# Sample retention reads over the full partition height, and the retention tail in two halves

## The chip, the cores and the metric

One core of one Trainium2 chip runs the whole step in one launch. The metric is the device time of that core in microseconds (us). The engines are TensorE (PE in the profile; PEld is its weight load), VectorE (DVE), ScalarE (ACT), GpSimd (POOL) and SyncE (SP); the last issues most of the DMAs. Each engine works its own instruction list in order, and they meet in semaphores (a wait is for a count, an instruction adds to one when it is done).

## The reference

One inference step of a two-layer decoder for a prompt of 256 tokens and 8 samples of one token each (264 columns in all), model width 1024. Layer 0 projects the normalized input once and splits it over two mixers: block-sparse attention (8 heads of 64, the samples reading paged keys and values of 1024 past tokens) and retention (8 heads of 64). Layer 1 is an mLSTM. Each layer ends with a gated feed-forward block. What matters here is layer 0's retention:

```python
def step(S, inp):
    ...
    att = jnp.einsum('bihd,bjhd->bhij', qj, kj) * d_mask
    o = jnp.einsum('bhij,bjhe->bihe', att, vj) + jnp.einsum('bihd,bhde->bihe', qj * d_in, S)
    S = S * g_chunk + jnp.einsum('bjhd,bjhe->bhde', kj * d_out, vj)
    return S, o
...
ob = head_rmsnorm(ob, ret_g) * jax.nn.silu(gb.astype(F32)).reshape(B, T, H_B, DV_B)
mix = jnp.concatenate([oa.reshape(B, T, W_A), ob.reshape(B, T, W_B).astype(x.dtype)], axis=-1)
return mix @ w_out, ka, va, s_new
```

For a sample the sequence has one step, so its output of head h is its query of 64 numbers times its 64x64 state, after the state has been decayed and the new key-value product added. The outputs of prompt and samples are then normalized per head of 64, gated, and go with attention's output into one projection. All outputs (states, keys, values, activations) are returned.

## The kernel before, in words

Activations stand turned, features on the 128 partitions and the 264 columns (256 prompt, 8 sample) along the free axis. A weight unit is 128 output features; a matmul by float32 weights is made of three (high part times high, high times low, low times high), so a unit has 24 matmuls (lines 1659 to 1661). ScalarE copies a unit's weights to their rounded high part (line 670), VectorE or GpSimd subtracts for the low part (lines 1135, 562). Four raw weight tiles and four high and low ones go round as rings.

z0 holds layer 0's projections, four tiles of 128 features per kind: two heads to a tile, head 2c in partitions 0 to 63 and head 2c+1 in 64 to 127. s0 holds the samples' retention states in the same way: four head pairs c, 8 samples b, 64 columns.

After the input projection each engine has a list over the 8 heads, written out by hand. PE's list is at lines 1892 to 1952: for each h scores, transposes and products of attention (attn_s, attn_p, attn_pv) and of prompt retention (ret_s, ret_pv, three matmuls each at lines 1825 to 1827 by causal_pv), the samples' state update (state_update, line 1870), and from h = 3 a value round (v_round, line 1761): 8 matmuls of 8 softmax columns against a value page of 128 tokens by 512. There are eight rounds, each for two pages of four samples; the pages' homes are tiles that are free by then, and SP issues their DMAs (v_pair, line 353) when the last reader is done. The pages of round 7 go where prompt attention's and retention's values stood, so SP waits for the last attn_pv and the last ret_pv (line 403) before it issues them.

ret_o(q, c) reads the samples' retention: for half q of the partitions, pair c and each sample, one matmul of 64x64 state against one query column, into bank 4 (line 1881). q = 0 stands at the end of head 7's turn, q = 1 at the end of the turn after it. VectorE copies the result into z0 (line 1326), and ScalarE the prompt's last outputs (ob_out(3), line 817).

The tail from there, by engine:
- ScalarE: one Square over four tiles, 1056 columns (line 860), attention's last output (attn_out(3), line 806), the high parts of weight units 28 and 29, a table load (line 683, in rsqrt_seed), logarithm and exponential over 1056 columns as the seed of an inverse square root (lines 685, 688), high parts of units 30 and 31, then the high parts of the four result tiles (mix_hi, line 872), of the sample attention (line 874) and the retention state's eviction (line 876). Each rsqrt_seed asks for its function table by an explicit preload.
- PE: the squares summed per head by a matmul with a block matrix of ones (ret_squares, line 1890), v_round(6), the prompt's new retention state (ret_state, line 1860, 32 matmul records into bank 0), v_round(7), then 8 small matmuls that gather the samples' attention output (samp_o, line 1950), then the output projection's unit 28 (bank 0 again, so it waits for line 876 too).
- VectorE: attn_lo(3) (line 1280), the four variances (line 1331), three Newton steps over 1056 columns (newton, lines 1148 to 1150), four gains (line 1336, which also wait for GpSimd's gating, line 558), four low parts (mix_lo, line 1340), the mask of the value products to each sample's own head after all 32 v_used (line 1345), the last low part (line 1348), the low part of unit 30.

bones is a constant 128x128 matrix with ones where row and column are in the same half of the partitions; its columns 0 and 64 are the masks of the two halves. kdec and ovv were both the tile tok_kb: the masked value products overwrite the decayed keys that ret_state reads.

## Time and profile before

| what | us |
| --- | --- |
| three runs | 868.81, 874.41, 872.5 |
| median of these | 872.5 |
| the profiled execution | 871.14 |
| its span, first to last instruction | 869.3 |
| PE busy | 807.8 |
| VectorE busy | 579.0 |
| ScalarE busy | 428.1 |
| GpSimd busy | 248.2 |
| mean granted PE clock | 0.957 |

The profile is of one execution; times in it are us from the first instruction. A matmul in float32 leaves two records. Matmuls overlap, so a busy PE is not PE at its peak. A window's granted clock is a share of 2.4 GHz: 1.00 is that level, 0.50 is 1.2 GHz, and values between are windows with both. The chain that ended last is followed backwards from the last instruction, at each step to what released it.

### The profile page before, as it was taken

What the parts mean: (1) busy time and instruction counts of PE and PEld (TensorE: products, weight loads), DVE (VectorE), ACT (ScalarE), POOL (GpSimd) and SP (SyncE); (2) the same over time, 40 slices, a digit from 0 to 9 for tenths busy, and PEclk for the clock granted to TensorE, in tenths of its full rate; (3) what the DMA queues carried; (4) which work ended last, traced back from release to release, by engine and by line L of the source; (5) the groups of instructions that cost most, each with busy time, mean ns of one, the idle gap of its engine ahead of it and who ended that gap; (6) DMA issues with size and microseconds to landing.
All of it is one profiled execution on the core that took longest, in us unless ns stands there. A gap on an engine that the chain in (4) does not pass through costs nothing.

```text
span 869.3 us, 17049 instructions
## 1 busy us (share of the span) xinstructions
PE 807.8 (93%) x6176; PEld 743.1 (85%) x6176; DVE 579.0 (67%) x920; ACT 428.1 (49%) x732; POOL 248.2 (29%) x239
## 2 busy tenths in 40 slices
PE   6899693999889999999999999799999999999997
PEld 4888582746589999999999999786688999999996
DVE  4149897351357988886557656669686888886553
ACT  5434243244536655555546333757365655555443
POOL 3795870130303332221110000353332323222010
PEclk9999996898889999999999999999899999999997
DMA  9689878575484665545557667216619655644531
GB/s 296 196 273 334 283 226 268 170 245 168 152 241 147 195 193 187 168 134 161 178 160 207 184 181 216 97 45 174 195 27 290 192 168 175 191 151 133 181 122 51
DMA packets 158806, 159.84 MB, mean 184 GB/s; under 512 B 14912, under 2 KB 140492, under 8 KB 158734
## 3 DMA queue, kind: packets, MB, share of 16 engines
q1 hardware_dynamic: 155200, 156.31, 57.5%
q10 hardware_dynamic: 3070, 2.16, 0.8%
q8 instruction: 34, 0.56, 0.3%
q0 software_dynamic: 480, 0.63, 0.2%
q14 instruction: 22, 0.18, 0.1%
HBM read 150.76 MB, written 8.50 MB: 183 GB/s over the span
## 4 chain that ended last, share of the span: by engine, by line
PE 79%; DVE 7%; issue 4%; ACT 4%; DMA 2%; POOL 2%; SPq 1%; ACTq 0%; DVEq 0%; POOLq 0%
PE bank L1659 22%; PE bank L1660 21%; PE bank L1661 21%; PE bank L1761 1%; DMA kv<-in_cache_k 1%; POOL w_lo L511 1%; ACT w_hi L670 1%; PE bank L1881 1%; PE bank L1825 1%; DVE w_lo L1135 1%; DVE sc_all L1195 1%; PE bank L2061 1%; PE bank L2108 1%; DMA w_raw<-in_ffn_w 1%; PE bank L1827 1%
## 5 line engine op out<-in xcount | busy, mean ns | idle before, releaser
L670 ACT ACTIVATE w_hi<-w_raw 128x1024 fp32r<-128x1024 f32 (+2 forms) x230 | 227.7, 992 | 232.1 <-PE bank L1661 222.8
L1135 DVE TENSOR_TENSOR w_lo<-w_raw,w_hi 128x1024 fp32r<-128x1024 f32 (+2 forms) x203 | 243.5, 1202 | 86.6 <-ACT w_hi L670 86.4
L1659 PE MATMUL bank<-actB_hi,w_hi 128*128 128x264 f32 x704 | 201.1, 286 | 1.5 <-DVE actB_lo L1141 1.5
L1660 PE MATMUL bank<-actB_lo,w_hi 128*128 128x264 f32 x704 | 200.0, 284 | 0.0
L1661 PE MATMUL bank<-actB_hi,w_lo 128*128 128x264 f32 x704 | 199.8, 284 | 0.0
L1659 PE MATMUL bank<-actA_hi,w_hi 128*128 128x264 f32 x624 | 187.9, 301 | 4.0 <-DVE w_lo L1135 1.0
L1660 PE MATMUL bank<-actA_lo,w_hi 128*128 128x264 f32 x624 | 182.0, 292 | 0.0
L1661 PE MATMUL bank<-actA_hi,w_lo 128*128 128x264 f32 x624 | 181.7, 291 | 0.0
L1659 PEld LDWEIGHTS bank<-actB_hi,w_hi 128*128 128x128 f32 x704 | 133.1, 189 | 2.2 <-DVE actB_lo L1141 2.0
L1660 PEld LDWEIGHTS bank<-actB_lo,w_hi 128*128 128x128 f32 x704 | 133.1, 189 | 0.1
L1661 PEld LDWEIGHTS bank<-actB_hi,w_lo 128*128 128x128 f32 x704 | 132.5, 188 | 0.0
L1659 PEld LDWEIGHTS bank<-actA_hi,w_hi 128*128 128x128 f32 x624 | 122.9, 197 | 10.1 <-issue 5.3
L1660 PEld LDWEIGHTS bank<-actA_lo,w_hi 128*128 128x128 f32 x624 | 123.2, 197 | 0.3
L1661 PEld LDWEIGHTS bank<-actA_hi,w_lo 128*128 128x128 f32 x624 | 122.3, 196 | 0.0
L1659 PE MATMUL bank<-hff_hi,w_hi 128*128 128x264 f32 x352 | 100.3, 285 | 0.0
L1661 PE MATMUL bank<-hff_hi,w_lo 128*128 128x264 f32 x352 | 99.9, 284 | 0.0
L1660 PE MATMUL bank<-hff_lo,w_hi 128*128 128x264 f32 x352 | 99.9, 284 | 0.0
L582 POOL TENSOR_TENSOR ffg<-ffg,fft 128x264 f32<-128x264 f32 x44 | 56.6, 1285 | 113.5 <-ACT fft L910 110.4
L504 POOL TENSOR_TENSOR sq<-sq 128x264 f32<-128x264 f32 x27 | 27.1, 1004 | 165.2 <-ACT sq L679 164.5
L1661 PEld LDWEIGHTS bank<-hff_hi,w_lo 128*128 128x128 f32 x352 | 66.4, 189 | 0.0
L1660 PEld LDWEIGHTS bank<-hff_lo,w_hi 128*128 128x128 f32 x352 | 66.2, 188 | 0.0
L1659 PEld LDWEIGHTS bank<-hff_hi,w_hi 128*128 128x128 f32 x352 | 66.1, 188 | 0.0
(375 smaller groups left out, 1120.2 us busy)
## 6 DMA issues: line engine op xcount, KB each, us to landing
w_raw<-in_ffn_w SPq DMA_DIRECT2D x44, 1024.0 KB, 5.3
kv<-in_cache_k SPq DMA_DIRECT2D x64, 256.0 KB, 4.1
w_raw<-in_c_w_in SPq DMA_DIRECT2D x16, 1024.0 KB, 5.6
w_raw<-in_ab_w_in SPq DMA_DIRECT2D x13, 1024.0 KB, 7.5
w_raw<-in_ffn_w SPq DMA_DIRECT2D x16, 768.0 KB, 4.5
w_raw<-in_ffn_w SPq DMA_DIRECT2D x16, 640.0 KB, 4.2
w_raw<-in_cache_v SPq DMA_DIRECT2D x16, 256.0 KB, 3.9
kv<-in_cache_v SPq DMA_DIRECT2D x16, 256.0 KB, 4.1
```

Source lines behind the costliest of these rows:

```text
L504: G.tensor_tensor(sq[:, 0, :], sq[:, 0, :], sq[:, k, :], ALU.add).then_inc(sem("sq_added"), 1)
L511: G.tensor_tensor(wlo[u % RING][:], raw[u // 2 % RING][:, :, first_col(u):first_col(u) + P], whi[u % RING][:].bitcast(F32), ALU.subtract). ...
L582: G.tensor_tensor(ffg[s][:], ffg[s][:], fft[s][:], ALU.mult).then_inc(sem("gated"), 1)
L670: A(whi[u % RING][:, 0:nk, :], raw[pair_of(u) % RING][:, 0:nk, first_col(u):first_col(u) + P], ACT.Copy).then_inc(sem("hi_ready"), 1)
L1135: V.tensor_tensor(wlo[u % RING][:, 0:nk, :], raw[pair_of(u) % RING][:, 0:nk, first_col(u):first_col(u) + P], whi[u % RING][:, 0:nk, :].bit ...
L1195: V.tensor_reduce(sc_all[:, 2 * ((j - 1) % 4):2 * ((j - 1) % 4) + 2, (j - 1) // 4, :], kv[(j - 1) % KRING][:].rearrange("p t (h d) -> p t ...
L1659: M(bank[b][:, 0:T], hi[:, k, :], src[0][:, k0 + k, :], start=first and k == 0, stop=False)
L1660: M(bank[b][:, 0:T], hi[:, k, :], src[1][:, k0 + k, :], start=False, stop=False)
L1661: ins = M(bank[b][:, 0:T], lo[:, k, :], src[0][:, k0 + k, :], start=False, stop=last and k == nk - 1)
L1761: ins = M(v_out(g, s), pts[:, page, 8 * b:8 * b + 8], v_home[n][s][:, t, :], start=False, stop=page == NPAGE - 1)
L1825: M(out[:, 0:128], v0, p[:, 0:128], start=True, stop=True)
L1827: return M(out[:, 128:256], v1, p[:, 256:384], start=False, stop=True)
```

## The change

- A new tile qm of 128 x 4 x 8 x 2. VectorE fills it before the first attention maximum: the samples' queries times the mask of one half in column 0, of the other in column 1. These two instructions count on the semaphore that the decayed keys count on.
- ret_o(c) is one matmul per sample over all 128 partitions: the 128x64 state of both heads against the two masked columns, so that each head's output is a column of its own in partitions 0 to 63. Pairs 0 and 1 are read in head 7's turn, 2 and 3 in the turn after. Each pair waits for its own state update. VectorE's copies take every second column.
- The tail's Square, seeds, Newton steps and gains run over two tiles at a time. The table for logarithm and exponential is asked for right after the Squares, and again in each of the two rsqrt_seed calls. Unit 29's high part moves behind the seeds, to those of 30 and 31.
- VectorE's mask of the value products (and its wait for all 32 of them) moves from behind mix_lo to between the two halves. Its tile ovv is tok_ka instead of tok_kb.
- PE does v_round(7) before ret_state.
- Layer 1's waits on head_sq count one more, since that semaphore now gets two counts in layer 0 (left out below).

```diff
--- before.py
+++ after.py
@@ -183,6 +183,7 @@
                 kv += [sbuf(su, f"kv{i}", [P, 2, 512]) for i in (4, 5)]
             s0 = sbuf(st, "s0", [P, 4, NB, DA])
             sm = sbuf(st, "sm", [P, 80])
+            qm = sbuf(st, "qm", [P, 4, NB, 2])
             pts = sbuf(st, "pts", [P, NPAGE, 64])
             rst = sbuf(st, "rst", [64, 512])
             dgs = sbuf(st, "dgs", [NB, NB, H])
@@ -190,7 +191,7 @@
             pg = sbuf(st, "pg", [1, NB * NPAGE], I32)
         zf = z0[:, :, :].rearrange("p a b -> p (a b)")
         kdec = tok["kb"]
-        ovv = tok["kb"]
+        ovv = tok["ka"]
         prd = rst[0:NB, :]
         sqf = sq[:, :, :].rearrange("p a b -> p (a b)")
         prow = [zf[0:32, 8 * T:8 * T + PAST], sqf[0:32, 0:PAST]]
@@ -857,13 +858,15 @@
             ob_out(3)
             act.wait_ge(sem("ob_sample"), 2)
             act.wait_ge(sem("ob_prompt"), 4)
-            A(z0[:, 0:4, :], z0[:, 8:12, :], ACT.Square).then_inc(sem("head_sq"), 1)
+            for a in (0, 2):
+                A(z0[:, a:a + 2, :], z0[:, 8 + a:10 + a, :], ACT.Square).then_inc(sem("head_sq"), 1)
+            act.preload_act_table_set("natural_log_exp_and_others")
             attn_out(3)
             act.wait_ge(sem("v_used"), 16)
-            for n in range(2):
-                split_hi(U_OUT0 + n)
-            rsqrt_seed("ret", 4, z0[:, 4:8, :], z0[:, 12:16, :], z0[:, 20:24, :])
-            for n in (2, 3):
+            split_hi(U_OUT0)
+            for a in (0, 2):
+                rsqrt_seed("ret", a + 2, z0[:, 4 + a:6 + a, :], z0[:, 12 + a:14 + a, :], z0[:, 20 + a:22 + a, :])
+            for n in (1, 2, 3):
                 split_hi(U_OUT0 + n)
 
             act.wait_ge(sem("v_used"), 24)
@@ -1144,7 +1147,7 @@
 
             def newton(name, n, v, t, y):
 
-                dve.wait_ge(sem(f"{name}_seed"), n)
+                dve.wait_ge(sem(f"{name}_seed"), n if name != "ret" else n // 2)
                 step(V.scalar_tensor_tensor(t, y, -0.5, y, ALU.mult, ALU.mult))
                 step(V.tensor_tensor(t, t, v, ALU.mult))
                 step(V.scalar_tensor_tensor(y, t, 1.5, y, ALU.add, ALU.mult))
@@ -1256,6 +1259,9 @@
                     k_step(j)
             samp_norm(0)
             dve.wait_ge(sem("roped"), 16)
+            for q in range(2):
+                V.tensor_scalar(qm[:, :, :, q], z0[:, TILE0["qb"]:TILE0["qb"] + 4, TP:T], bones[:, 64 * q:64 * q + 1], None, ALU.mult
+                                ).then_inc(sem("k_decayed"), 1)
 
             def attn_max(h):
                 s = h % 2
@@ -1321,29 +1327,34 @@
             ret_weights(H - 2)
             ret_weights(H - 1)
 
-            dve.wait_ge(sem("ret_o"), 2)
+            dve.wait_ge(sem("ret_o"), 4)
             for q in range(2):
                 V.tensor_copy(z0[64 * q:64 * q + 64, 8:12, TP:T],
-                              bank[4][64 * q:64 * q + 64, 0:32].rearrange("p (c b) -> p c b", c=4)).then_inc(sem("ob_sample"), 1)
+                              bank[4][0:64, 0:64].rearrange("p (c b q) -> p c b q", c=4, q=2)[:, :, :, q]).then_inc(sem("ob_sample"), 1)
             attn_lo(3)
+
+            def ret_scale(a):
+                newton("ret", a + 2, z0[:, 4 + a:6 + a, :], z0[:, a:a + 2, :], z0[:, 20 + a:22 + a, :])
+                dve.wait_ge(sem("mix_gated"), 2)
+                for c in range(a, a + 2):
+                    V.scalar_tensor_tensor(z0[:, c, :], z0[:, 24 + c, :], gains[:, G_RET + c:G_RET + c + 1], z0[:, 20 + c, :],
+                                           ALU.mult, ALU.mult).then_inc(sem("ret_mix"), 1)
+
             for c in range(4):
                 dve.wait_ge(sem("ret_ss"), c + 1)
                 V.tensor_scalar(z0[:, 4 + c, :], bank[SQ_BANK[c]][:, 0:T], 1.0 / DA, EPS, ALU.mult, ALU.add).then_inc(sem("ret_var"), 1)
             dve.wait_ge(sem("ret_var"), 4)
-            newton("ret", 1, z0[:, 4:8, :], z0[:, 0:4, :], z0[:, 20:24, :])
-            dve.wait_ge(sem("mix_gated"), 2)
-            for c in range(4):
-                V.scalar_tensor_tensor(z0[:, c, :], z0[:, 24 + c, :], gains[:, G_RET + c:G_RET + c + 1], z0[:, 20 + c, :],
-                                       ALU.mult, ALU.mult).then_inc(sem("ret_mix"), 1)
+            ret_scale(0)
+            dve.wait_ge(sem("v_used"), 32)
+            for t in range(2):
+                V.tensor_tensor(ovv[:, t, :].rearrange("p (h d) -> p h d", h=H), bank[(7, 3)[t]][:, :].rearrange("p (h d) -> p h d", h=H),
+                                cst[:, C_HMASK:C_HMASK + 8].unsqueeze(2).to_broadcast([P, H, DA]), ALU.mult).then_inc(sem("samp_own"), 1)
+            ret_scale(2)
             for c in range(4):
                 dve.wait_ge(sem("mix_hi"), c + 1)
                 V.tensor_tensor(actA[1][:, 4 + c, :], z0[:, c, :], actA[0][:, 4 + c, :].bitcast(F32), ALU.subtract
                                 ).then_inc(sem("mix_lo"), 1)
 
-            dve.wait_ge(sem("v_used"), 32)
-            for t in range(2):
-                V.tensor_tensor(ovv[:, t, :].rearrange("p (h d) -> p h d", h=H), bank[(7, 3)[t]][:, :].rearrange("p (h d) -> p h d", h=H),
-                                cst[:, C_HMASK:C_HMASK + 8].unsqueeze(2).to_broadcast([P, H, DA]), ALU.mult).then_inc(sem("samp_own"), 1)
             dve.wait_ge(sem("mix_hi"), 5)
             V.tensor_tensor(actA[1][:, 0:4, TP:T], bank[4][:, 0:32].rearrange("p (c b) -> p c b", c=4),
                             actA[0][:, 0:4, TP:T].bitcast(F32), ALU.subtract).then_inc(sem("mix_lo"), 1)
@@ -1854,7 +1865,7 @@
 
             def ret_state():
                 claim(0, "ob_prompt", 5)
-                pe.wait_ge(sem("k_decayed"), 2)
+                pe.wait_ge(sem("k_decayed"), 4)
                 for h in range(H):
                     for t in range(2):
                         ins = M(bank[0][0:64, DA * h:DA * h + DA], kdec[:, t, DA * h:DA * h + DA],
@@ -1870,22 +1881,19 @@
                 M(bank[3][r:r + 64, :], tks["kb"][:, DA * h:DA * h + DA], vdg[h % 2].rearrange("p b e -> p (b e)"),
                   start=True, stop=True).then_inc(sem("kv_outer"), 1)
 
-            def ret_o(q, c):
+            def ret_o(c):
 
                 if c == 0:
-                    pe.wait_ge(sem("s_new"), 4)
-                    if q == 0:
-                        claim(4, "ob_sample", 2)
-                r = slice(64 * q, 64 * q + 64)
+                    pe.wait_ge(sem("k_decayed"), 2)
+                    claim(4, "ob_sample", 2)
+                pe.wait_ge(sem("s_new"), c + 1)
                 for b in range(NB):
-                    ins = M(bank[4][r, 8 * c + b:8 * c + b + 1], s0[r, c, b, :], zt("qb", c)[r, TP + b:TP + b + 1],
-                            start=True, stop=True)
-                if c == 3:
-                    ins.then_inc(sem("ret_o"), 1)
+                    ins = M(bank[4][0:64, 16 * c + 2 * b:16 * c + 2 * b + 2], s0[:, c, b, :], qm[:, c, b, :], start=True, stop=True)
+                ins.then_inc(sem("ret_o"), 1)
 
             def ret_squares(c):
 
-                pe.wait_ge(sem("head_sq"), 1)
+                pe.wait_ge(sem("head_sq"), c // 2 + 1)
                 claim(SQ_BANK[c], "ret_var", c + 1)
                 M(bank[SQ_BANK[c]][:, 0:T], bones, z0[:, c, :], start=True, stop=True).then_inc(sem("ret_ss"), 1)
 
@@ -1932,8 +1940,8 @@
                 if h >= 3:
                     v_round(h - 3)
                 if h >= 7:
-                    for c in range(4):
-                        ret_o(h - 7, c)
+                    for c in range(2 * h - 14, 2 * h - 12):
+                        ret_o(c)
             ret_pv(H - 2)
             ret_pv(H - 1)
             attn_pv(H - 1)
@@ -1941,8 +1949,8 @@
             for c in range(4):
                 ret_squares(c)
             v_round(6)
+            v_round(7)
             ret_state()
-            v_round(7)
             claim(4, "mix_lo", 5)
             pe.wait_ge(sem("samp_own"), 2)
             for t in range(2):
...
```

## Rows read from the trace of the kernel before

**Rows 1.** The page: the chain that ended last, by engine.
```profile
PE 79%; DVE 7%; issue 4%; ACT 4%; DMA 2%; POOL 2%; SPq 1%; ACTq 0%; DVEq 0%; POOLq 0%
```

**Rows 2.** The chain in order of time, 209 to 247 us: start, us, what.
```profile
209.29 4.91 PE bank L1881 x64
214.19 0.62 PE bank L1825 x2
...
219.10 1.83 PE bank L1761 x16
220.93 3.82 PE bank L1881 x64
...
226.21 0.39 ACT z L817
...
228.04 1.89 ACT w_hi L670 x2
...
229.95 1.28 ACT L683
...
231.24 1.09 ACT z L685
...
233.56 1.40 DVE z L1148
...
237.56 1.71 DVE z L1336 x4
239.26 1.38 DVE actA_lo L1340 x4
240.64 1.21 DVE tok_kb L1345 x2
...
241.99 3.19 PE bank L1950 x16
...
246.12 0.56 PE bank L1659
```

**Rows 3.** PE in order of time: start, us, line, tile, idle before.
```profile
180.43 3.14 PE L1761 MATMUL bank<-w_raw,pts 128*8 128x512 f32 x16
...
232.07 2.08 PE L1860 MATMUL bank<-tok_vb,tok_kb 128*64 128x64 f32 x32
236.80 0.60 PE L1761 MATMUL bank<-v_head,pts 128*8 128x512 f32 x2 [2.65 <-DMA z<-in_cache_v]
```

**Rows 4.** VectorE in order of time: start, us, line, tile, idle before.
```profile
224.79 0.41 DVE L1326 COPY z<-bank 64x32 f32<-64x32 f32 x2 [5.09 <-PE bank L1881]
...
229.01 1.77 DVE L1331 TENSOR_SCALAR z<-bank 128x264 f32<-128x264 f32 x4 [0.51 <-PE bank L1890]
```

**Rows 5.** The chain in order of time, at 144 and at 190 us.
```profile
144.56 0.48 DVE smx L1265
...
190.59 0.36 PE bank L1825 x2
```

**Rows 6.** Windows: length, busy time of five engines, granted PE clock, DMA.
```profile
211.50:212.50 1.00, 1.00 (x14) 1.00 (x14) 0.00 (x0) 0.00 (x0) 0.00 (x0) 0.59 0.00 0
212.50:218.00 5.50, 5.50 (x32) 4.49 (x32) 0.00 (x0) 2.27 (x3) 0.00 (x0) 0.50 0.01 3
...
225.50:227.30 1.80, 1.80 (x11) 1.55 (x8) 0.00 (x0) 1.00 (x2) 0.57 (x1) 0.50 0.00 0
234.10:236.80 2.70, 0.05 (x1) 0.03 (x1) 2.63 (x3) 1.24 (x2) 0.00 (x0) 1.00 0.98 327
...
238.80:242.00 3.20, 0.01 (x1) 0.05 (x1) 3.04 (x8) 0.92 (x3) 0.00 (x0) 1.00 1.10 345
242.00:245.20 3.20, 3.16 (x16) 3.07 (x16) 0.00 (x0) 0.00 (x1) 0.00 (x0) 0.56 1.25 281
246.10:249.10 3.00, 2.98 (x13) 3.00 (x14) 1.78 (x2) 0.00 (x0) 0.00 (x0) 0.50 1.04 340
```

**Rows 7.** What the DMA queue of SP waited for, 184 to 252 us.
```profile
SPq L350 <- PE bank L1827: 20.3, 1, 20.3
```

More of the change, by code:

```diff
@@ L2094, in head_squares @@
             def head_squares(h):
-                pe.wait_ge(sem("head_sq"), h + 2)
+                pe.wait_ge(sem("head_sq"), h + 3)
                 return M(bank[7][0:H, 256:512], sel[:, H - 1 - h:2 * H - 1 - h], z1[:, h, 0:TP], start=False, stop=h == H - 1,
@@ L2156, in _ @@
             claim(4, "h1_var", 1)
-            pe.wait_ge(sem("head_sq"), H + 2)
+            pe.wait_ge(sem("head_sq"), H + 3)
             for h in range(H):
```

## The prediction

> **What bounds the kernel now.** I read the chain that ended last first: 79% of the span is TensorE (PE) and 7% VectorE [rows 1]. So a saving counts only where it lies on that chain. Followed in order of time, the chain runs on PE without a gap from 209.29 to 226.19 us, through both runs of the sample retention reads (L1881: 4.91 us and 3.82 us), then leaves PE: ScalarE's copy L817 to 226.60, squares, table load, seed, three VectorE Newton steps, gain, split, own-value mask, the 16 gather matmuls L1950, ScalarE's eviction L876, and PE's first output-projection matmul at 246.12 [rows 2]. I call the end of L817 (226.60) T; the tail from T to 246.12 is 19.5 us. After it the chain is PE alone for some 200 us, so what is gained up to that point is kept. Second came the windows by stage, for the granted clock and third PE's order of time and the waits of SP's DMA queue, for what is late next; their rows are named where they are used.
>
> **The reads.** Before: 4 pairs x 8 samples x 2 halves = 64 matmuls, 128 records (an fp32 matmul leaves two), 4.91 + 3.82 = 8.73 us, all on the chain. After: one matmul per pair and sample, 128 rows by 64 columns against two masked columns: 32 matmuls, 64 records. The nearest row of that shape is L1860, 128x64 weights against 64 columns: 2.08 us for 32 records including the tail of the last one, about 60 ns each [rows 3]; the second run of L1881 gives 3.82/64 = 60 ns, the first, mostly at half clock, 77 ns. So 64 x 60 ns = 3.8 us, and the term is 8.73 - 3.8 = **-4.9 us** (bounds 64 x 57 to 64 x 77 ns: -5.1 to -3.8). The new wait for each pair's state is met long before: VectorE's last update comes in head 6's turn, the first read in head 7's.
>
> **The masks.** Two VectorE multiplies of 128x32 before the first attention maximum. No such operation stands here; two copies of 64x32 took 0.41 us together [rows 4]. VectorE leads the chain there (L1265, attention's mask addition [rows 5]), and behind the masks in its queue stands attn_max(0), for which ScalarE's first exponential waits. I take **+0.4**; the bounds are 0 (covered by PE's units 24 to 27) and 0.4.
>
> **The clock in that stretch.** The reads are narrow, and after 2.3 us of the first run the granted clock falls: 0.59 in 211.5 to 212.5, 0.50 (1.2 GHz) to 218; it falls again at the end of the second run and stands at 0.50 from 225.5 to 227.3 [rows 6]. What follows pays: the first piece of a retention product takes 0.62 us instead of 0.36 [rows 5]. By that ratio the 4.9 us from 214.19 to the value round at 219.10 would be 2.8 at full speed, of which I count 2.0, since the clock is back before its end; the last attention product, at half clock too, would be some 0.4 shorter. Each run now lasts 1.9 us, shorter than the 2.3 after which the clock fell. But it is followed by only some microseconds of other work, and I cannot tell whether that holds the clock. Bounds 0 and -2.4; I take the middle, **-1.2**.
>
> **The tail.** All times from T. Squares in halves let PE start 0.4 us earlier, but the explicit table load (1.28 us, the length of L683's [rows 2]) now stands before the last attention copy, and VectorE's attn_lo(3), ahead of the variances in its queue, waits for that copy: variances from 3.4 rather than 2.4. Each of the two seeds issues its own table load too. ScalarE's queue after T: squares 1.2, load 1.3, copy 0.4, one weight split 0.95 (two took 1.89), load 1.3, logarithm and exponential 0.65 each (1.09 at 1056 columns; a fixed part stays when they are halved): first seed at 6.5; load and the same pair again: second seed at 9.1. The first half's Newton steps and gains are done at 9.6. All this is earlier than what comes next, and so costs nothing:
>
> The new wait. VectorE now waits for all 32 value products *before* the second half's Newton steps. Behind that wait stand the second ret_scale, all mix_lo, and the split of weight unit 30; ScalarE's last two mix_hi and PE's output projection wait for those. The last value round needs pages whose DMAs the SP queue issues only after the last attention product (it waited 20.3 us for it [rows 7]); PE started that round at 236.80, released by this DMA, 10.2 after T [rows 3]. The issue follows PE's work, so it moves with T and 10.2 stays. From there: value round 1.9 (1.83 at 219.10 [rows 2]) to 12.1; own-value masks 1.2 to 1.3, to 13.4; three Newton steps over 528 columns: from 233.56 to 237.56 three took 4.0 us at 1056, 1.33 each; an operation of 264 takes 0.44 (1.77/4 [rows 4]); linearly 0.74, so 2.2 to 15.6; two gains at 1.71/4 each to 16.5; four splits 1.4 to 17.9; last split (half of 0.41, by the copies) and hand-over 0.45 to 18.4. PE's own path: ret_state, which used to fill the wait for the DMA, now stands behind the round: 2.1 to 14.2, gather 3.2 to 17.4, and 0.95 from its end to the first output matmul (245.18 to 246.12): 18.4. So the halves do not save the 6 us that they take out of the queue; 18.4 against 19.5, -1.1.
>
> With ret_state's 2.1 us gone from the gap, PE idles 2.65 + 2.1 = 4.8 us before the value round. In the rows the clock stayed at 1.00 through the idle 2.7 us from 234.1 and through the round, but after 3.2 idle us (238.8 to 242.0) the gather ran at a mean of 0.56 [rows 6]. A value round mostly at half clock (the one at 180.43) took 3.1 us [rows 3], +1.2, and the tail is then 19.6: a gain gone. The Trainium skill ("TensorE: Matmul & The Clock Gate", section "HAM oscillation — how this bites in real kernels") has the same rule, that a PE that waits for a DMA between bursts starts the next burst at half clock; the trace agrees for the 3.2 us gap (0.56) and not for the 2.65 us one (1.00). By that rule the tail gives +0.1, without it -1.1.
>
> In return PE is busy from the round up to about 1 us before the output projection, whose first 13 records now run at 0.50 and take 3.0 us, 1.5 more than at full speed [rows 6]. Bounds of the tail: -2.6 (full clock throughout: 18.4, and 1.5 saved) to +1.7 (round and ret_state both at half, 3.4 us each: PE's path 21.2). I take -1.1, plus half of the round's loss (0.6), plus 0.5 for a ret_state partly at half clock, less half of the start's gain (0.7): **-0.7**.
>
> **Sum.** -4.9 + 0.4 - 1.2 - 0.7 = -6.4. Against the profiled execution's own 871.14 us (span 869.3 and 1.8 around it) that is 864.7. The median of the three runs, 872.5, stands 1.4 higher; I go halfway and forecast **865.4 us**. All bounds together: -5.1 - 2.4 - 2.6 + 0 = -10.1 and -3.8 + 0 + 1.7 + 0.4 = -1.7, with the same 0.7 added: 861.7 to 870.1.
>
> **Rivals.**
> 1. *The clock never falls* between the reads and the output projection, or falls only in the idle gap. For: runs of 1.9 us are shorter than any after which it fell. Against: the value round at 180.43 also ran mostly at half clock (3.14 us), with no narrow read near [rows 3]. Every clock term at its good end: -4.9 + 0.4 - 2.4 - 2.6 = -9.5, 862.3 us.
> 2. *The tail turns over*: the long idle before the value round puts round and ret_state at half clock and the clock still falls after each run of reads. -4.9 + 0.4 + 0 + 1.7 = -2.8, 869.0 us. For: the 3.2 us gap; against: the round itself is dense work.
> 3. *The transfer is not moved by T*: if the value pages land when they did, at 236.8, the tail ends 8.2 later at 245.0, 1.1 before the old 246.12, and the shorter reads only lengthen the idle time: -1.1 + 0.4, 871.1 with the 0.7. Against: the queue's 20.3 us wait ends on the PE product, not on traffic.
> 4. *Slower: the wide read is priced by the array it fills.* If a record with 128 rows costs what one of L1950 costs (128x128 weights against 4 columns: 3.19/16 = 199 ns, mostly at half clock [rows 2]) the reads take 12.8 us, +4.0 instead of -4.9; with the rest (no clock gain) 4.0 + 0.4 - 0.7 = +3.7, 875.5 us. It turns slower from 8.73/64 = 136 ns a record. Against: L1860 at 60 ns.
>
> **Chances.** Forecast 0.55, rival 1 0.20, rival 2 0.15, rival 3 0.04, rival 4 0.06. Range 861.5 to 870.0: it takes in rivals 1 and 2 and leaves out 3 and 4. One per cent, 8.7 us, is about what a measurement of this kernel tells from no change (its three runs spread over 5.6 us). Faster by more than 1% (below 863.8) is rival 1 and little else: 0.20. Slower by more than 1% needs rival 4 at its dear end: 0.03. Within 1%: 0.77.
>
> **What would show it.** Right: 64 records of the read line in two runs of 1.9 us; the SP queue's value issue some 6 us earlier; PE's last round again released by that DMA, about 10 us after L817's successor; VectorE idle before the own-value masks for about 2.5 us, released by PE; output projection starting near 240. Wrong: reads over 100 ns a record; the own-value masks not waiting (then the halves gain more than I say); the output projection starting less than 3 us earlier; or a clock column that is 1.00 from 209 to 227 at the new times, which is rival 1.

## The result and the profile after

| | before | after |
| --- | --- | --- |
| first measurement, median of 9 and 9 runs | 870.59 | 857.7 |
| lowest and highest | 866.67, 875.0 | 856.66, 865.89 |
| the profiled execution, its span | 871.14, 869.3 | 862.78, 861.0 |

The ratio is 0.9878 with a 95% interval of 0.9848 to 0.9908. The forecast of 865.4 us and its range were too high: 12.9 us went, where the sum had 6.4. The nine runs of the changed kernel fall into two groups, four from 862.78 to 865.89 and five from 856.66 to 857.7. The granted clock parts them: 0.957 to 0.961 over the whole run in the four, 0.967 to 0.971 in the five.

The page of the changed kernel, its chain by engine, answers to [rows 1]; it is still TensorE's:

```profile
PE 78%; DVE 7%; issue 4%; ACT 3%; DMA 3%; POOL 2%; SPq 1%; ACTq 0%; DVEq 0%; POOLq 0%
```

The chain in order of time, 213 to 246 us (start, us, what; the lines stand 1 to 11 later than before), answers to [rows 2]:

```profile
214.05 1.78 PE bank L1891 x29
...
216.99 0.36 PE bank L1836 x2
...
220.47 1.96 PE bank L1891 x32
...
224.24 0.33 SPq L354
...
227.86 5.82 DMA z<-in_cache_v
...
233.82 3.71 PE bank L1772 x16
237.56 1.29 DVE tok_ka L1350 x2
...
243.41 0.39 PE bank L1670
```

The reads (L1891) are two runs of 32 records, 1.9 and 2.0 us, 61 ns a record; the first run's last records stand between those of the next operation. The retention product between them takes 0.36 us and not 0.62. Then the chain leaves the engines: after the last attention product SP issues the value pages (L354), their transfer takes until 233.69, the last value round (L1772) 3.71 us, and only then come VectorE's own-value masks (L1350). The chain of before, in the execution shown ahead, had none of this; it ran through ScalarE's and VectorE's own work. ScalarE's copy L818 ended at 223.83, which is T here.

TensorE in order of time answers to [rows 3] (start, us, line, tile, idle before):

```profile
233.82 1.03 PE L1772 MATMUL bank<-v_head,pts 128*8 128x512 f32 x2 [5.32 <-DMA z<-in_cache_v]
...
237.35 2.19 PE L1871 MATMUL bank<-tok_vb,tok_kb 128*64 128x64 f32 x32
239.47 1.95 PE L1958 MATMUL bank<-cst,tok_ka 128*128 128x4 f32 x16
243.41 0.39 PE L1670 MATMUL bank<-actA_hi,w_hi 128*128 128x264 f32 x1 [2.00 <-DVE actA_lo L1359]
```

After 5.32 us of waiting a record of the round takes 1.03 us; before, after 2.65 us, 0.60 [rows 3].

Windows of the changed kernel answer to [rows 6] (length, busy time of five engines, granted clock, DMA); the last three are late in the step:

```profile
176.00:190.00 14.00, 14.00 (x53) 5.61 (x52) 4.54 (x11) 5.15 (x19) 4.05 (x5) 0.51 0.65 205
205.00:228.00 23.00, 22.45 (x213) 13.65 (x212) 4.20 (x14) 12.35 (x25) 2.54 (x2) 1.00 0.44 144
230.00:238.00 8.00, 4.18 (x25) 1.13 (x26) 3.47 (x6) 6.40 (x9) 2.60 (x2) 0.57 1.06 356
...
243.40:246.40 3.00, 2.99 (x17) 2.99 (x18) 2.22 (x2) 0.00 (x0) 0.00 (x0) 0.67 1.07 349
...
560.00:575.00 15.00, 13.30 (x97) 11.58 (x95) 6.29 (x10) 9.87 (x18) 14.79 (x7) 1.00 0.00 1
610.00:625.00 15.00, 13.07 (x101) 10.07 (x100) 12.05 (x18) 5.89 (x16) 5.26 (x3) 1.00 0.70 211
655.00:670.00 15.00, 13.44 (x104) 12.66 (x103) 12.86 (x27) 10.58 (x17) 4.38 (x9) 1.00 0.73 231
```

Windows of the kernel before at the first and the last three places:

```profile
180.00:185.00 5.00, 5.00 (x33) 1.73 (x25) 2.12 (x6) 2.10 (x8) 1.64 (x2) 0.66 0.97 325
...
566.00:571.00 5.00, 5.00 (x28) 4.80 (x26) 3.27 (x5) 2.53 (x5) 4.92 (x3) 0.66 0.02 3
617.00:625.00 8.00, 7.23 (x25) 4.46 (x25) 3.73 (x6) 0.89 (x4) 0.77 (x1) 0.57 0.72 221
665.00:670.00 5.00, 5.00 (x25) 4.60 (x26) 3.14 (x6) 4.18 (x6) 0.90 (x5) 0.66 1.04 319
```

The window 205 to 228 is the clock's share of the gain: full from before the reads to after them, where it fell twice before. The last three windows are a gain in code that the change does not touch: before, they held some 13.7 us at half clock (an estimate from their granted clocks), after, none. Cutting both spans at the same three events shows where the 8.3 us between the profiled executions went:

| stretch | before | after | difference |
| --- | --- | --- | --- |
| start to the first read | 209.29 | 214.05 | +4.8 |
| first read to T | 17.31 | 9.78 | -7.5 |
| T to the output projection's first matmul | 19.52 | 19.58 | +0.1 |
| from there to the end of the span | 623.2 | 617.6 | -5.6 |

Of the +4.8, 0.9 are there before the first instruction that the change adds; 0.3 are the masks (chain at 145.45, two of them); some 3.5 arise at 176 to 190 us, where the granted clock is 0.51 in this execution and fell only from 180 to 185 in the one before.

The mean clock of the projection's first 3 us (0.67, and 0.50 before [rows 6]) is not a gain: half clock begins there later and lasts as long. The first 24 records of the projection take 4.71 us after and 4.56 before.

### The profile page after: what moved, and what is told of

The parts are those of the page before. It is cut to its first block, busy times and chain, and to the rows that moved or that the text cites. A ratio compares the mean times of both kernels' runs of the same rounds, so it can differ in the third digit from the quotient of the medians.

```text
span 861.0 us, 16931 instructions
## 1 busy us (share of the span) xinstructions
PE 799.4 (93%) x6112; PEld 732.1 (85%) x6112; DVE 580.7 (67%) x925; ACT 430.8 (50%) x737; POOL 248.2 (29%) x239
## 4 chain that ended last, share of the span: by engine, by line
PE 78%; DVE 7%; issue 4%; ACT 3%; DMA 3%; POOL 2%; SPq 1%; ACTq 0%; DVEq 0%; POOLq 0%
PE bank L1670 22%; PE bank L1671 21%; PE bank L1672 21%; PE bank L1772 2%; DMA kv<-in_cache_k 1%; POOL w_lo L512 1%; DVE sc_all L1198 1%; DVE w_lo L1138 1%; PE bank L1836 1%; PE bank L2069 1%; ACT w_hi L671 1%; PE bank L2116 1%; DMA z<-in_cache_v 1%; DMA w_raw<-in_ffn_w 1%; DMA z<-in_x_sample 1%
```

## The experiments

The theory: the change is worth the reads (-4.8) and the half clock that they caused (-2.7), its tail is worth nothing, because the last round after the longer wait runs at half clock, and what lies beyond is the clock falling at other places of an execution, which, by this theory, has nothing to do with the change. Rivals: the tail's halves bring a gain of their own; or the fewer falls late in the step belong to the change. Tails are from the end of ScalarE's copy (T) to the first matmul of the output projection.

**The changed kernel again, and the one before again.**

> The changed kernel itself, profiled once more. Theory A (reads -4.8 us and the following stretch at full clock -2.4, tail 0; all the rest is where the granted clock falls, which differs between executions of one kernel): the ratio is near 0.988 again, the reads take 1.9 us twice, the tail from the last prompt retention copy to the output projection takes 18 to 20 us, and the half-clock stretches stand at other places than in the first profile (not both a long one at 176 to 190 us and none from 560 to 670). Theory B (the tail in halves shortens the kernel by itself): the tail takes under 18 us here, and the first profile was an unlucky one.

> The kernel of before, profiled once more. Theory A: the half-clock stretches beside the reads (211 to 219 and 225 to 229 us) come again, because the reads cause them; those at 566 to 571, 617 to 625 and 665 to 670 us may be absent or moved, because nothing near them is fixed. Rival (each half-clock stretch belongs to its place in the program): all of them come again at the same instructions, and then the 6.7 us that the changed kernel saved after 560 us need a cause in the change.

The changed kernel had a median of 862.41 (8 runs, 855.98 to 866.37), the one before 869.57 (25 runs, 863.18 to 876.53): ratio 0.992, interval 0.9888 to 0.9953. That is -7.2 us and not -12.9, with the same instructions. Its 855.98 came at a granted clock of 0.967, its 866.37 at 0.951. The profile repeats the stretch of the change: clock 1.00 from 205 to 228, a tail of 18.9 us, 618.2 us from there to the end. It does not repeat the rest: the clock was down at 615 to 620, where the first execution had it full:

```profile
205.00:228.00 23.00, 22.45 (x210) 14.04 (x213) 4.16 (x13) 11.70 (x24) 2.43 (x1) 1.00 0.49 153
615.00:620.00 5.00, 5.00 (x23) 2.40 (x21) 1.96 (x3) 0.92 (x5) 1.10 (x1) 0.66 0.79 235
```

The kernel before, profiled again (871.53), had half clock beside its reads again (215 to 223 and 225 to 229; one microsecond of each below), a tail of 19.3 and 622.1 us after it, and full clock at 566, where its first profile had it down:

```profile
216.00:217.00 1.00, 1.00 (x5) 0.67 (x4) 0.00 (x0) 0.99 (x2) 0.00 (x0) 0.50 0.00 0
...
226.00:227.00 1.00, 1.00 (x10) 1.00 (x10) 0.29 (x2) 0.00 (x0) 0.00 (x0) 0.50 0.00 0
```

So the fall beside the narrow reads goes with the kernel; the others differ between executions of one kernel. From the first read to T (by PE's order of time) it takes 9.84 or 9.85 us in all eleven profiles with the new reads, and 17.4, 17.4 and 18.0 in the three with the old ones. What it is in the new reads that keeps the clock up, the shorter run, the full height or the second column, was not tested apart. Nor does the fall come at a fixed point of the old reads: in the first profile it came 2.3 us into them, in the second about 1.4 us after the end of their first run, which ran at full clock throughout.

This second profile of before also has what the change was held to bring: its last value round waited 4.05 us for the pages, ran at half clock (3.70 us) and released the own-value masks. So the late round is no mark of the change alone.

**The reads alone** (with their masks; tail as before) and **the tail alone** (reads as before):

```diff
-                    for c in range(4):
-                        ret_o(h - 7, c)
+                    for c in range(2 * h - 14, 2 * h - 12):
+                        ret_o(c)
```

> The full-height reads and their masks alone, with the old tail. Theory A: nearly the whole gain, 6 to 8 us off (ratio 0.991 to 0.993 of before if the clock elsewhere is as before, within 2 us of the changed kernel), reads 1.9 us twice, the work between them at full clock. Theory B: only 4 to 5 us off, with the changed kernel 4 us or more faster than this one.

> The tail in two halves with masks between and ret_state behind the last value round, with the old half-height reads. Theory A: within 2 us of before, tail 18.5 to 20 us, the last value round released by its DMA about 10 us after the last prompt retention copy and mostly at half clock (3 to 3.7 us). Theory B: 3 to 6 us faster than before.

The reads alone: 864.48 (12 runs), ratio 0.9925, interval 0.9895 to 0.9954; tail 19.5, and no half clock beside the reads:

```profile
205.00:225.00 20.00, 19.01 (x184) 11.89 (x176) 3.89 (x11) 10.92 (x21) 3.44 (x2) 1.00 0.38 128
```

The tail alone: 871.36 (12 runs), ratio 1.0031, interval 1.0006 to 1.0055, so rather dearer than cheaper; its tail took 19.7 us. Its round waits and pays as in the full change, and ret_state pays too (2.98 and not 2.08):

```profile
236.03 1.03 PE L1768 MATMUL bank<-v_head,pts 128*8 128x512 f32 x2 [4.87 <-DMA z<-in_cache_v]
...
239.56 2.98 PE L1867 MATMUL bank<-tok_vb,tok_kb 128*64 128x64 f32 x32
```

The gain is that of the reads. Their median is 2.1 us above that of the full change, which the two intervals do not part; a small gain of the tail beside the new reads is neither shown nor ruled out. The reads alone kept all three late falls (623.0 us after the projection's start).

**The wait for the pages taken away**: round 7's pages go into the raw tiles of an earlier round, which are free early; two weight loads stand behind.

```diff
-                  head_pairs + [tok["va"], as_pair(zf[:, 16 * T:16 * T + 1024])]]
+                  raw_pairs[4:8]]
...
-            v_pair(7, 0, ("attn_pv", H), ("ret_pv", H))
...
+            for s in range(4):
+                v_pair(7, s, ("v_used", 5 + s))
+            out0_raw(2, 30)
+            out0_raw(3, 32)
```

> The changed kernel, but the last value round's pages go to the two raw weight tiles that round 1 has left, so that their DMAs start some 20 us before the round, and the last two output weight loads wait for the last round instead. Theory A (the DMA of these pages, and PE's idle time before it, hold the new tail): no idle PE before the last round, the round at full clock (1.9 us), the tail from the last prompt retention copy to the output projection 15 to 16.5 us instead of 19 to 19.6, and the kernel 3 to 4 us faster than the changed one. Rival (VectorE's and ScalarE's own chain in halves holds the tail): tail over 18.5 us, same time as the changed one.

859.01 (6 runs), ratio 0.9858, interval 0.981 to 0.9906. The round runs at full clock right behind round 6, and the tail is 17.1 us, where the two profiles of the changed kernel have 19.6 and 18.9: about 2 less, and short of the 15 to 16.5 expected. TensorE of this run:

```profile
225.38 1.90 PE L1770 MATMUL bank<-w_raw,pts 128*8 128x512 f32 x16
...
237.96 0.59 PE L1668 MATMUL bank<-actA_hi,w_hi 128*128 128x264 f32 x1 [4.03 <-DVE actA_lo L1357]
```

Its VectorE in the same stretch:

```profile
231.78 2.24 DVE L1149 SCALAR_TENSOR_TENSOR z<-z 128x528 f32<-128x528 f32 x1
234.05 0.71 DVE L1150 TENSOR_TENSOR z<-z 128x528 f32<-128x528 f32 x1
```

And its GpSimd:

```profile
231.09 2.37 POOL L561 TENSOR_TENSOR w_lo<-w_raw,w_hi 128x1024 fp32r<-128x1024 f32 x1 [3.75 <-ACT w_hi L669]
```

The next limit is ScalarE's and VectorE's own chain, with one Newton step of 2.24 us instead of 0.71 beside GpSimd's subtraction. And TensorE, idle for 4.03 us, starts the output projection at half clock; its first 24 records take 5.65 us and not 4.71.

**ret_state back in the gap**, ahead of round 7:

```diff
-            v_round(7)
             ret_state()
+            v_round(7)
```

> The changed kernel with ret_state put back before the last value round, into PE's wait for the pages. Theory A: the pages land when they did, about 10 us after the last prompt retention copy; VectorE still waits for the round; the tail is at most 1.5 us shorter (only if the round runs at full clock), the time within 2 us of the changed kernel. Rival (ret_state behind the round is what ate the halves' gain): tail 17 us or less.

863.86 (10 runs), ratio 0.9927, interval 0.9896 to 0.9957; tail 18.5. The wait is 2.40 us, shorter than the 2.65 after which the round ran at full clock before, and the round runs at half clock all the same:

```profile
232.10 1.03 PE L1772 MATMUL bank<-v_head,pts 128*8 128x512 f32 x2 [2.40 <-DMA z<-in_cache_v]
```

Three more profiles show this round: the second one of before, the reads alone, and the masks last again (below):

```profile
239.43 1.03 PE L1761 MATMUL bank<-v_head,pts 128*8 128x512 f32 x2 [4.05 <-DMA z<-in_cache_v]
231.21 1.03 PE L1765 MATMUL bank<-v_head,pts 128*8 128x512 f32 x2 [2.66 <-DMA z<-in_cache_v]
225.06 0.60 PE L1772 MATMUL bank<-v_head,pts 128*8 128x512 f32 x2 [4.35 <-DMA z<-in_cache_v]
```

The round begins at half clock after 2.40, 2.66 and 4.05 us and at full clock after 2.65 and 4.35 (the last falls to half within the round). So the length of the wait alone does not decide, in either direction; what does stays open. **Dense work in the gap** instead: five matmuls of 512 columns into a free bank, read by nobody.

```diff
             v_round(6)
+            pe.wait_ge(sem("attn_lo"), 4)
+            for n in range(5):
+                M(bank[0][:, :], ones[:], cst[:, 0:512], start=True, stop=True)
             v_round(7)
```

> The changed kernel with five float32 matmuls of ones, 512 columns each (about 4.3 us), put into PE's idle time before the last value round; their result is overwritten. Theory A (the round runs at half clock because PE idles before it): the round takes 1.9 us instead of 3.7, the own-value masks come 1.8 us earlier after the round's start, the tail is 17 to 18 us. Rival (the round is slow for another reason, its operands or the DMA traffic beside it): it still takes 3 us or more, tail unchanged.

860.52 (6 runs), ratio 0.9874, interval 0.9827 to 0.992. TensorE in order of time:

```profile
228.89 4.56 PE L1954 MATMUL bank<-cst,ones 128*128 128x512 f32 x10
233.83 0.60 PE L1772 MATMUL bank<-v_head,pts 128*8 128x512 f32 x2 [0.38 <-DMA z<-in_cache_v]
...
237.67 1.95 PE L1961 MATMUL bank<-cst,tok_ka 128*128 128x4 f32 x16
241.72 0.59 PE L1670 MATMUL bank<-actA_hi,w_hi 128*128 128x264 f32 x1 [2.10 <-DVE actA_lo L1359]
```

Its windows:

```profile
230.00:238.00 8.00, 7.62 (x60) 3.83 (x58) 5.11 (x9) 6.83 (x10) 3.08 (x2) 1.00 1.06 364
241.70:244.70 3.00, 2.98 (x13) 2.98 (x14) 2.24 (x2) 0.00 (x0) 0.00 (x0) 0.50 0.84 210
```

The round begins 9.5 us after T, in the two profiles of the changed kernel 10.0 and 9.6; the wait for the pages is filled, the clock stays at 1.00 and the tail is 17.4: about the two microseconds that the round had lost. The projection's start, at 0.50, does not take this back: its first 24 records take 4.61 us (4.71 in the changed kernel). In this profile, then, the half-clock round is what had eaten the tail's gain. This execution also had 623.4 us from the projection to the end, with all three late falls, and so had the one before it (623.8). Both hold the change's reads and its tail in halves; the late falls are not something that it always does away with.

**The masks last again**, behind the second half and the splits, halves kept (the block of two mask instructions moves behind the mix_lo loop).

> The changed kernel with the own-value masks, and their wait for the last value round, back behind the splits. Theory A: the halves then run early, VectorE idles before the masks, and the gather comes later; the tail is 18 to 20 us, no gain and no loss beyond 1.5 us, because the pages' landing and the round stand in front of both orders. Rival (the masks' place between the halves is what costs): 2 us or more faster than the changed kernel.

863.11 (10 runs), ratio 0.9925, interval 0.9889 to 0.9962. Its tail was 22.1 us (T at 216.04), over the 18 to 20 expected:

```profile
226.47 2.77 DVE z L1152
...
232.28 1.21 DVE tok_ka L1356 x2
...
233.62 3.56 PE bank L1958 x16
...
238.13 0.56 PE bank L1670
```

The masks come 16.2 us after T instead of 13.7, and the gather behind them runs at half clock (3.56 and not 1.95). One Newton step takes 2.77 us beside GpSimd's subtraction, too. In this one profile the place between the halves has the shorter tail; the median is that of the changed kernel within the scatter. This execution began its reads at 206.2 us, 7.8 earlier than the first one of the changed kernel: its own time does not show the longer tail, and it shows how far single executions part before the change's place.

**What hides behind the round: the two further table loads**, left out of the changed kernel, and then of the one with early pages as well:

```diff
-                act.preload_act_table_set("natural_log_exp_and_others")
+                if name != "ret":
+                    act.preload_act_table_set("natural_log_exp_and_others")
```

> The changed kernel without the two table loads of its two retention seeds (the set is loaded once, before the last attention output). If the tail is set by TensorE's half-clock round and the wait for its pages, as I hold, the loads lie beside that: the tail from the last retention copy to the first output-projection matmul stays within 0.5 us of 19.6 us, and the time is that of the changed kernel, 856 to 866 us. If ScalarE's chain sets the tail already, the tail falls by up to 2.6 us, to 17 us.

> Pages of round 7 early, and the two table loads left out. In the run with the pages early the chain lay on ScalarE and VectorE, with two loads of 1.28 us in it. Theory: the tail falls from 17.1 to 14.5 us and the time by up to 2.6 us, to a median of 854 to 860 us. Rival: VectorE's first Newton step of the second half, 2.24 us instead of 0.71, or the splits take the place of the loads, and the tail stays over 16 us.

On the changed kernel: 860.79 (4 runs), ratio 0.991, interval 0.987 to 0.995, tail 18.6 us. This lies between the expectations, but at the end of "hidden": from the masks to the projection it took 5.86 us, as after (5.85), the masks still waited for the round, and the second profile of the changed kernel, with the loads, had 18.9. On the kernel with early pages: 859.13 (4 runs), ratio 0.9882, interval 0.9854 to 0.9911, tail 17.4 where 14.5 was hoped for. The rival was right; the steps that start earlier now meet GpSimd's subtractions. VectorE of that run:

```profile
225.15 1.44 DVE L1150 SCALAR_TENSOR_TENSOR z<-z 128x528 f32<-128x528 f32 x1 [0.78 <-ACT z L688]
...
227.36 2.83 DVE L1152 SCALAR_TENSOR_TENSOR z<-z 128x528 f32<-128x528 f32 x1
```

Its GpSimd:

```profile
223.64 2.38 POOL L561 TENSOR_TENSOR w_lo<-w_raw,w_hi 128x1024 fp32r<-128x1024 f32 x1 [1.50 <-ACT w_hi L669]
227.27 2.35 POOL L561 TENSOR_TENSOR w_lo<-w_raw,w_hi 128x1024 fp32r<-128x1024 f32 x1 [1.25 <-ACT w_hi L669]
```

**Dense work on top of both** (early pages, one load), before and behind the sample's gather:

```diff
             claim(4, "mix_lo", 5)
+            for n in range(2):
+                M(bank[4][:, :], ones[:], cst[:, 0:512], start=True, stop=True)
             pe.wait_ge(sem("samp_own"), 2)
...
             ins.then_inc(sem("samp_o"), 1)
+            for n in range(4):
+                M(bank[7][:, :], ones[:], cst[:, 0:512], start=True, stop=True)
```

> The same with six matmuls of 512 columns, whose result nobody reads, on TensorE's idle time around the sample's output (two before, four behind). Theory: as TensorE has then no long wait before the output projection, this begins at full clock (0.22 us a matmul) and not at half (0.42), and its first 14 matmuls gain 2.5 to 3.5 us: a median of 852 to 857 us and a ratio of 0.980 to 0.986, under both kernels. Rival: the clock falls before or after all the same, and the time is that of the run without them within 1 us.

862.46 (4 runs), ratio 0.9919, interval 0.9898 to 0.994, tail 21.0: a miss for theory and rival. The two in front did not hold the clock over the 2.49 us of waiting that were left, the gather took 3.37 us, and the four behind, at half clock, 5.59 us: the projection's operand was ready at 234.81, its first matmul ran at 238.61. From there it did run at full clock: 24 records in 3.47 us.

```profile
233.59 5.59 PE L1963 MATMUL bank<-cst,ones 128*128 128x512 f32 x8
```

With four in front and two behind:

> The run before with its six extra matmuls divided otherwise: four before the sample's output, in the wait in which TensorE's clock fell, and two behind it. Theory: a matmul takes 0.99 us at full clock, so the four end before the sample's masks do and delay nothing; the clock does not fall before the sample's output (1.9 us and not 3.4), the two end before the projection's operand is ready, and the output projection begins 17 to 18 us after the last retention copy at full clock: a median of 853 to 858 us. Rival: the clock falls in this stretch all the same, or the extra work is paid for by a fall at another place, and the median stays at 858 to 863 us.

860.92 (6 runs, 851.23 to 863.88), ratio 0.9875, interval 0.9827 to 0.9923. In its place it does what was expected:

```profile
232.84 3.70 PE L1955 MATMUL bank<-cst,ones 128*128 128x512 f32 x8
237.32 1.95 PE L1959 MATMUL bank<-cst,tok_ka 128*128 128x4 f32 x16 [0.78 <-DVE tok_ka L1349]
...
241.82 0.39 PE L1669 MATMUL bank<-actA_hi,w_hi 128*128 128x264 f32 x1 [0.73 <-DVE actA_lo L1358]
```

The clock stays at 1.00 from 191 us to 610, the tail is 17.3 us and the projection starts at full speed (24 records in 3.17 us). From T to the end of these 24 records it is 20.5 us, against 24.3 and 23.6 in the two profiles of the changed kernel. But the median is not under the other kernels by more than the runs scatter: the profiled execution had half clock from 177 to 191, and at 610 and 658. Its 851.23, at a granted clock of 0.979, is the shortest run of all. Against the kernel before, this one and the one with early pages are each faster by their intervals; that either beats the changed kernel is not shown.

## Why the prediction was wrong, point by point

| step | forecast | in the profiled execution |
| --- | --- | --- |
| reads | -4.9 | -4.8 |
| masks | +0.4 | +0.3 |
| clock in that stretch | -1.2 | -2.7 (first read to T, -7.5, less the reads) |
| tail, T to the projection's first matmul | 0.0 (-1.1 + 0.6 + 0.5) | +0.1 |
| projection's start | -0.7 | +0.2 (its first 24 records) |
| everything else | 0 | +4.5 before it, -5.8 behind it |

Two steps failed: the clock term, at less than half of its size, and "everything else", which was put at nothing. The forecast of 865.4 is 7.7 above the first measurement and 3.0 above the second.

- **The reads and the masks** were right in mechanism and size. A wide read with its two columns takes 61 ns a record, as the old read with one column (60) and L1860 with 64 columns (60); neither the rows nor these columns set the price, and rival 4 falls. The round began 10.0 us after T, so rival 3 falls too.
- **The clock in that stretch** was mis-sized: -1.2 where -2.7 came, beyond even the better bound of -2.4. I took the middle between "falls as before" and "does not fall". It did not fall at all, in any of the eleven profiles with the new reads. That is the first half of rival 1; the middle was the value with the least behind it, since the rows gave only the two ends.
- **The tail** to the first matmul came out right, in part by luck. Seed, gains and transfer came as worked out: the first half's Newton steps began 6.7 us after T (6.5 forecast), its gains were done at 9.8 (9.6), the round began at 10.0 (10.2), and SP's wait for the last product fell from 20.3 [rows 7] to 12.9 us:

```profile
SPq L351 <- PE bank L1838: 12.9, 1, 12.9
```

  But I counted half of the round's loss at half clock (0.6) and 0.5 for a ret_state partly at half clock. The round lost 1.8 (3.71 us and not 1.9), ret_state ran at full clock beside the chain (2.19), and the rest of the path was 0.6 shorter than forecast. These errors cancel; the case worked out beside it, 19.6 us, is met (19.58) with a round counted at 3.1 that took 3.71. The 0.7 to be won at the projection's start did not come: PE still waited 2.00 us before it, and half clock began later and lasted as long. The Trainium skill's rule ("TensorE: Matmul & The Clock Gate", section "HAM oscillation — how this bites in real kernels") that I had weighed half holds for the 5.32 us wait, and in the second profile of before for its 4.05. The run with ret_state in the gap shows the same after 2.40 us, so the 2.65 us row that had spoken against it was no safe witness. Behind 4.35 us (the masks last) the rule does not hold: that round began at full clock.
- **"What is gained up to that point is kept"** is the other step that failed, and by the most. It took the rest of the kernel for constant. It is not: from the projection's start to the end it took 617.6 to 623.8 us over fourteen profiled executions, and the first read of the changed instructions began anywhere from 206.2 to 214.7 us in the eleven that have them. Half-clock stretches come and go there without any edit near. Two executions that hold the change's reads and its halves had 623.4 and 623.8, and the one before 623.2 and 622.1; so no profile shows this as an effect of the change. The prediction's own sign, a projection starting less than 3 us earlier, came for this reason: 243.41 is 2.7 before 246.12, and 7.5 counted from the first read.

With the measured terms the change is worth -4.8 + 0.3 - 2.7 + 0.1 = -7.1 us up to the projection's first matmul. The second measurement gave -7.2, the first -12.9, with five runs in a row at a granted clock of 0.967 and more. Taken together, 17 runs of the changed kernel have a mean of 861.0 and 74 of the one before 869.6, a difference of 8.6 +/- 1.9 (95%, from the scatter of the runs): the 7.1 lies within it, the forecast's 6.4 does not. So the shown part of the miss is the clock term. The first measurement's further 4 to 6 us are not explained. Scatter is the likely reading: the three runs shown beforehand spread over 5.6 us, those of one kernel later over 10 and 13, and a range built from one execution's rows did not hold that. But the record leaves a rival: seven of the changed kernel's 17 runs had a clock of 0.967 or more, and none of the 66 runs of before with a clock on record (0.966 at most). The full clock at the reads raises the mean by some 0.006 (an estimate: before, the 25 us from 205 on had 0.80, a fifth of 25 us in 869), which explains most of this and perhaps not all: nine of the 66 have 0.961 or more. Whether the change makes such a clock more frequent was not tested, and none of those seven runs was profiled. What makes the clock fall or not at 176 to 190 and 560 to 670 us stays open.

## What to carry to other kernels

Price a narrow TensorE operation twice: by its own time, and by the work behind it that runs at half clock (here 2.7 us beside 4.8). When an edit puts a wait for a transfer in front of dense TensorE work, look at the granted clock of the burst behind it before counting the queue time it frees. Before trusting a difference of 1%, take a second set of runs and cut both traces at the same events: what changes outside the edited stretch does not belong to the edit until a second execution repeats it.

## What the runs showed of the hardware that was not expected

- The same instructions meet half clock at different places in different executions, and the time goes with it: 855.98 us at a mean granted clock of 0.967, 866.37 at 0.951.
- A VectorE step over 528 columns takes 0.71 us alone and 1.44 to 2.83 beside GpSimd's subtraction of a weight split that began before it; in each of the rows above it ends 0.56 or 0.57 us after GpSimd does, whenever it began. This reads as a wait, not as a slower step. The Trainium skill ("SBUF — State Buffer", section "🔬 SBUF: two separate sides") describes this as one pair of ports that whoever starts first holds for a whole instruction; these rows agree.
- An explicit preload loads the table again even where it is in place: three loads of 1.28 us in the changed kernel (225.12, 227.76, 230.39 us), where the run without the last two has one. Leaving these out did not shorten the tail beyond what two profiles of one kernel differ by: 18.6 beside 19.6 and 18.9, and 17.4 beside 17.1 with early pages.
- The last value round in one and the same order of work began at full clock after a wait of 2.65 us (the kernel before) and at half clock after 2.66 (its reads alone changed); elsewhere it began at half clock after 2.40 and at full clock after 4.35.
